# Where the short sequences' x is modulated, and where the first group's affine is written

### Which function is being tuned?

```python
mod = silu(c) @ w_ada + b_ada
sh1, sc1, g1, sh2, sc2, g2 = split(mod, 6)
h = x * (1 + sc1) + sh1
a_b, a_c, a_x, g_u, g_v, p_x = split(h @ w_in)
y_a = a_b * conv3(a_c * a_x)
y_b = g_u * (tril(w_s) @ layer_norm(g_v) + b_s)     # in chunks of 128 positions
y_c = pooled_means_minus_token(p_x) @ pool_w * pool_scale
x = layer_norm(alpha * x + g1 * (concat(y_a, y_b, y_c) @ w_out))
h2 = x * (1 + sc2) + sh2
x = layer_norm(alpha * x + g2 * (square(relu(h2 @ w_up)) @ w_down))
```

### What was edited?

`x0_affine` writes its result to a bank of PSUM (0 or 2) instead of `htmp` in SBUF, and `x0_feature` splits from there. `x0_sample` is called in `mixer(0)` behind the second pair of gatings instead of ahead of `mixer(0)`, and computes in place in `xt[:, 4]` instead of into `acc[:, 0]`.

```diff
-                act.activation(htmp[:, k % 2, 0:GT], x0_chunk[k // 2][:, GT * (k % 2):GT * (k % 2) + GT], ACT.Identity,
+                act.activation(ps[:, 2 * (k % 2), :], x0_chunk[k // 2][:, GT * (k % 2):GT * (k % 2) + GT], ACT.Identity,
                                bias=modT[:, SH1 * KD + k, 0:1], scale=modT[:, SC1 * KD + k, 0:1]
                                ).then_inc(x_tmp, 1)
...
             def x0_sample():
                 dve.wait_ge(xs_in, 16)
-                x = acc[:, 0, 0:KD * ST].rearrange("p (k b t) -> p k b t", k=KD, b=NB)
                 for half in range(2):
-                    ks = slice(4 * half, 4 * half + 4)
                     src = xt[:, 4, 4 * ST * half:4 * ST * half + 4 * ST].rearrange("p (k n) -> p k n", k=4)
+                    src = src.rearrange("p k (b t) -> p k b t", b=NB)
                     mul, add = (modT[:, q * KD + 4 * half:q * KD + 4 * half + 4, 1:].unsqueeze(3)
                                 .to_broadcast([P, 4, NB, DT]) for q in (SC1, SH1))
-                    modulate_sample(x[:, ks], src.rearrange("p k (b t) -> p k b t", b=NB), mul, add)
-                x = acc[:, 0, 0:KD * ST].rearrange("p (k n) -> p k n", k=KD)
+                    modulate_sample(src, src, mul, add)
+                x = xt[:, 4, 0:KD * ST].rearrange("p (k n) -> p k n", k=KD)
                 signal(split(hA[:, 0, :, GT:GT + ST], hA[:, 1, :, GT:GT + ST], x), xs_split, 1)
...
             def x0_feature(k):
                 dve.wait_ge(x_tmp, k + 1)
-                signal(split(hA[:, 0, k, 0:GT], hA[:, 1, k, 0:GT], htmp[:, k % 2, 0:GT]), x_split, k + 1)
+                signal(split(hA[:, 0, k, 0:GT], hA[:, 1, k, 0:GT], ps[:, 2 * (k % 2), :]), x_split, k + 1)
...
                             sgu_tile(s, t, gated)
                         sync()
                         dve.wait_ge(sgu_evac, 4 * s + gated)
+                        if first and gated == 4:
+                            x0_sample()
...
             tables_turned()
             for k in range(KD):
                 x0_feature(k)
-            dve.wait_ge(ada_T, ADA_FIRST)
-            x0_sample()
             dve.wait_ge(s_pre, 32)
```

### Where does the old version spend its time?

How to read it: one execution, slowest core, us unless ns; L and a number is a source line. 1 busy time by engine, 2 the same in 40 slices (tenths; PEclk the granted TensorE clock), 3 DMA queues, 4 the chain that set the end, 5 groups by cost and what they waited for, 6 DMA issues and landing times.

```text
span 2043.8 us, 27572 instructions
## 1 busy us (share of the span) xinstructions
PE 2010.5 (98%) x10278; PEld 1688.6 (83%) x10278; DVE 1434.8 (70%) x1866; ACT 895.6 (44%) x1242; POOL 1458.0 (71%) x1117
## 2 busy tenths in 40 slices
PE   8899999999999999999999999999999999999996
PEld 5678888888987888888888888888888899999995
DVE  3456697795857355587888576889767778775786
ACT  3223222222133654456555554665454655444442
POOL 4355898863433677788888788897788876666686
PEclk9999999999999999999999999999999999999998
DMA  9687888953433545545445545445654534454341
GB/s 348 251 269 237 250 276 245 291 173 129 148 98 99 181 140 163 191 140 173 133 145 187 205 163 167 155 125 156 213 187 143 175 109 140 144 183 147 122 147 47
DMA packets 134623, 357.48 MB, mean 175 GB/s; under 512 B 12785, under 2 KB 46490, under 8 KB 131418
## 3 DMA queue, kind: packets, MB, share of 16 engines
q1 hardware_dynamic: 133625, 352.58, 52.9%
q10 hardware_dynamic: 864, 3.15, 0.5%
HBM read 321.22 MB, written 34.44 MB: 174 GB/s over the span
## 4 chain that ended last, share of the span: by engine, by line
PE 94%; DVE 3%; POOL 0%; issue 0%; ACT 0%; DVEq 0%; POOLq 0%
PE ps L1237 30%; PE ps L1238 30%; PE ps L1239 30%; PE ps L1478 1%; PE ps L1337 1%; PE ps L1248 1%; PE ps L1549 1%; DVE st L1646 0%; DVE acc L1831 0%; PE ps L1265 0%; DVE htmp L1836 0%; DVE acc L1830 0%; DVE xt L2191 0%; DVE xt L2192 0%; PE ps L1351 0%
## 5 line engine op out<-in xcount | busy, mean ns | idle before, releaser
L899 POOL TENSOR_TENSOR w_hilo<-w_raw,w_hilo 128x512 fp32r<-128x512 f32 x890 | 1280.8, 1469 | 550.5 <-ACT w_hilo L1003 550.4
L1003 ACT ACTIVATE w_hilo<-w_raw 128x1024 fp32r<-128x1024 f32 x445 | 470.4, 1058 | 522.6 <-PE ps L1239 412.1
L1237 PE MATMUL ps<-hA,w_hilo 128*128 128x512 f32 (+1 forms) x1760 | 620.5, 353 | 0.7 <-DVE acc L1865 0.7
L1238 PE MATMUL ps<-hA,w_hilo 128*128 128x512 f32 (+1 forms) x1760 | 618.8, 352 | 0.0
L1239 PE MATMUL ps<-hA,w_hilo 128*128 128x512 f32 (+1 forms) x1760 | 618.6, 352 | 0.0
L1237 PEld LDWEIGHTS ps<-hA,w_hilo 128*128 128x128 f32 x1760 | 330.7, 188 | 45.5 <-issue 2.4
L1238 PEld LDWEIGHTS ps<-hA,w_hilo 128*128 128x128 f32 x1760 | 330.6, 188 | 41.5
L1239 PEld LDWEIGHTS ps<-hA,w_hilo 128*128 128x128 f32 x1760 | 330.6, 188 | 41.3
L2064 DVE TENSOR_TENSOR acc<-acc,ps 128x512 f32<-128x512 f32 x270 | 177.6, 685 | 69.3 <-PE ps L1239 66.2
L1237 PE MATMUL ps<-w_hilo,hid_a 128*128 128x512 f32 x450 | 177.8, 395 | 0.1
L1239 PE MATMUL ps<-w_hilo,hid_a 128*128 128x512 f32 x450 | 175.4, 390 | 0.0
(11 more groups left out here) (234 smaller groups left out, 2776.2 us busy)
## 6 DMA issues: line engine op xcount, KB each, us to landing
w_raw<-in_w_up SPq DMA_DIRECT2D x128, 512.0 KB, 3.5
w_raw<-w_mix SPq DMA_DIRECT2D x124, 512.0 KB, 3.2
w_raw<-in_w_down SPq DMA_DIRECT2D x97, 512.0 KB, 3.6
w_raw<-in_w_in SPq DMA_DIRECT2D x64, 512.0 KB, 4.6
xt<-in_w_ada SPq DMA_DIRECT2D x20, 1024.0 KB, 7.3
w_raw<-in_w_out SPq DMA_DIRECT2D x32, 512.0 KB, 4.6
xt<-x_norm SPq DMA_DIRECT2D x19, 512.0 KB, 5.2
xt<-in_w_down SPq DMA_DIRECT2D x36, 256.0 KB, 5.1
```

The lines of the kernel that those rows point to most:

```text
L899: ins = pool.tensor_tensor(W[:, g % SLOTS, 1, cols], raw[:, g % RAW, cols], W[:, g % SLOTS, 0, cols], ALU.subtract)
L1003: act.activation(W[:, g % SLOTS, 0, :], raw[:, g % RAW, :], ACT.Copy).then_inc(hi_done, 1)
L1237: pe.matmul(out, w_hi, x_hi, start=start, stop=False)
L1238: pe.matmul(out, w_hi, x_lo, start=False, stop=False)
```

### What were the times without the change?

| | |
|---|---|
| time, median of 3 runs (lowest to highest) | 2045.82 us (2044.94 to 2047.01) |
| profiled execution, its own time | 2045.5 us |
| its span | 2043.8 us |
| busy: PE, DVE, ACT, POOL | 98%, 70%, 44%, 71% |
| chain that ended last: PE, DVE | 94%, 3% |
| granted TensorE clock, 50 to 60, 60 to 70, 70 to 80 us | 0.92, 0.74, 1.00 |
| A14 and A15 (chain of waits): first matmuls at | 92.74 and 94.90 us |
| a block of `w_ada`, issue to landing, 72 to 112 us | 3.8 to 8.0 us, median 5.9 |
| matmuls (chain of waits) from 62.64 us, seven of them | about 0.43 us each; behind them 0.23 us |
| gating products of two tiles, 32 matmuls, at 73.58 us | 1.90 us |

### Faster or slower?

Change in run time: +0.28%.

The kernel after takes 2051.47 us (median of 8 runs, 2049.85 to 2053.41), the kernel before in the same comparison 2045.37 us (8 runs, 2044.94 to 2047.01). The ratio is 1.0028, 95% interval 1.0019 to 1.0037: 6.1 us slower. The profiled execution of after took 2053.15 us, one of the slower of its eight, so its trace shows more loss (7.6 us of span) than the median does.

The account below looks back on a forecast made before the run. TensorE, busy for 98% of the span with 94% of the chain of waits, was taken as the bound; a 6.3 us gain against a 7.4 us loss gave +1.1 us, rounded up to 2047.2 us, between 2042.5 and 2051.

Parts of the forecast that it names:

- The sum: Whole kernel: gain of 6.3 us against loss of 7.4 us, +1.1 us, rounded up to 2047.2 us.
- the gain: First group on TensorE: 3.9 us from an earlier copy for the bias product plus 2.4 us of clock, 6.3 us.
- the loss: At block 15's product on TensorE: a new wait of about 5 us plus about 2.4 us of lowered clock, 7.4 us.
- the tiny operations behind them up to the copy at 59.82: VectorE, behind v's statistics: all move 3.9 us earlier, once sample's x no longer takes 5.3 us ahead of them.
- the predicted 0.3 us: TensorE's bias product: of its 4.24 us wait for the copy, some 0.3 us stays.
- The wait was taken as 5 us: TensorE, product of block 15: starting at 94.90 us before, it waits about 5 us for the block landing at 99.7.
- the clock as 2.4: TensorE, behind the new wait for block 15: lowered clock costs about 2.4 us, as behind the bias product's wait.
- the block's way from issue to landing: SyncE's load of block 15: leaves at about 93.8 us and lands 5.9 us later, at 99.7 us.
- The affine into PSUM: VectorE's casts: may lengthen by 0.3 us, while TensorE has over a microsecond in hand there.

### Why was the prediction wrong?

**The main cause.** VectorE's work on sample's x, moved behind the gatings, gives its signal at 90.6 us instead of at 49.3. In SyncE's one queue a load of `w_down` waits for that signal, and block 15 of `w_ada` stands behind it: it leaves at 91.99 us instead of 84.77. Its product on TensorE (A15; A14 and A16 are those of the blocks next to it) waits 6.80 us for it, then takes 1.94 instead of 1.07 us at a lowered clock. From A14 to A16 the kernel after takes 18.70 us, the kernel before 9.75. With block 15 put ahead of that load, and all else of the change kept, the stretch takes 9.71 us and the kernel 2044.14 us; with nothing but a later wait put in front of the `w_down` load in the kernel before, that kernel takes 2055.71 us. The kernel after takes 2051.47, the kernel before 2045.37.

**What was right.** The prediction named this queue, the block, and the lowered clock behind the wait. It put the time at 2047.2 us, its range up to 2051.0, with no change beyond 0.2% as the likeliest outcome; the measured loss was 6.1 us, 0.28%. The sum failed in the sizes of both of its terms, by 4.9 us in the gain and by 1.6 us in the loss.

**The gain, predicted 6.3 us, measured 1.4.** With sample's x out of the way, VectorE was to take the statistics of `v` 3.9 us earlier, and with them all that leads to the bias product, the next work of TensorE. The step that failed: "the tiny operations behind them up to the copy at 59.82 come 3.9 us earlier". That moved a chain of 13 operations as a block, as if its 6.7 us were its own. The statistics began 3.1 us earlier (46.26 against 49.34 us; the first of them now waits for v's product), but the chain then took 8.9 instead of 6.7 us, because six of its operations instead of four took 1.2 us instead of 0.16. They are slow while GpSimd subtracts, and that stretch of GpSimd ended at 58.0 us before and at 58.1 after. With GpSimd held back until the chain was done, all 13 took 0.16 to 0.17 us and the chain 2.5 us. The Trainium skill has the rule in "SBUF — State Buffer", section "SBUF: two separate sides": VectorE and GpSimd share a pair of SBUF ports as an exclusive lock, held for a whole instruction, which a VectorE operation needs when it has two inputs in SBUF or runs in a two-port mode. The trace agrees in the durations: a slow operation takes 1.2 us, and one subtraction of GpSimd beside it 2.54 / 2 = 1.27 us. So the bias product waited 3.13 us instead of the predicted 0.3 us, and the clock fell all the same: 0.83 from 60 to 70 us, against 0.74 before. The 1.4 us that were won are 0.9 us of that wait and 0.5 us of clock (from the bias product to the next product of `w_ada` 8.3 instead of 8.8 us).

**Nor was 6.3 us to be had with the loads as they were.** The next blocks of `w_ada` that TensorE needs, 10 and 11, had not landed by then. In the trace of before, block 11 left at 58.40 us and took 8.4 us, so it landed at 66.8, and its product, A11, which began at 71.70, could have begun at most 4.9 us earlier. In the two traces in which the bias product did not wait for the copy, A11 waited for its block: 2.15 us with block 15 put ahead, and 2.79 us with GpSimd held back as well, and in the latter the clock fell again. There A11 began 3.9 and 3.4 us ahead of before, but both runs had also sent block 11 off 0.9 and 2.1 us later. The kernel with GpSimd held back took 2045.00 us, no less than with block 15 put ahead alone (2044.14).

**The loss, predicted 7.4 us, measured 9.0.** The wait was taken as 5 us and is 6.80 - 0.61 = 6.2; the clock as 2.4 and is 2.8. The mechanism held, the mis-sized term is the block's way from issue to landing: it was given 5.9 us, a median in which smaller loads of `w_down` were counted, and took 7.7 us. The trace of before had that number: block 15 took 7.7 us there too. The delay of the issue itself was nearly right, since sample's x took 3.4 us in VectorE's idle gap, where 4 had been taken. That the block landed at 99.7 us, the time forecast, is luck: it left 1.8 us earlier than the 93.8 forecast, most of that because TensorE and with it the gatings ran 1.4 us ahead, and took 1.8 us longer. With 7.7 us in the place of 5.9 the sum would still have come to only 2.9 us more than before; the gain is the larger miss.

**The affine into PSUM** was taken as free. No cost showed: with the affine alone moved, the kernel took 2045.65 us against 2045.67 for the kernel before beside it, and the interval leaves room for about 2 us either way.

### What carries over to other kernels?

When an operation is moved later, list every wait on its signal, and for each what stands behind that wait in its queue: here a load that nobody needed for a while held up a block that was needed some 10 us later, and the cure was to put the block's load ahead. Before a chain of short operations is moved as a block, look at the longest among them: here operations on four numbers that took seven times as long as their twins went with another engine's work, and the end of that work set the end of the chain. For the duration of a load, take that of the very load where the trace has it, not a median over loads of other sizes. And a wait removed is worth only the distance to the next one, which is to be sought on the same engine's next inputs.

### What did the runs show of the hardware?

An operation of VectorE on 128x4 numbers in SBUF took 0.16 us alone and about 1.2 us while GpSimd subtracted 128x512 tiles, a chain of 13 of them 2.5 us and 8.9 us. The statistics of v, which VectorE reads from PSUM, kept their 0.7 us beside the same work of GpSimd, and so did their aggregation, from 128x6 numbers in SBUF, at 0.18 us. Operations on 128x256 tiles in SBUF took 0.42 us alone and 1.40 us beside it.

After waits of TensorE of 2.79, 6.80 and 7.27 us the product of a block of `w_ada` took 1.93 to 1.94 instead of 1.07 us, and the lowered clock cost 1.9 to 2.8 us up to the next such product that did not follow a wait. After a wait of 2.15 us, with block 15's load put ahead, such a product kept its 1.07 us. The bias product took 1.98 us after a wait of 4.24 us, in before; in after, behind a wait of 3.13 us, it took 1.09 us, and only the matmuls that followed were slow, about 0.43 instead of 0.23 us each, up to 64.7 us.
